# Eight-core decoder trunk: x, x1 and x2 transposed by SyncE's transfers instead of by TensorE

**Profiler page.** The page is one execution under the profiler, slowest core; times in us unless marked ns, Lnnn a source line. Parts: engine busy times, 40 slices in busy tenths (PEclk is TensorE's granted clock), DMA queues, the critical chain, the costliest instruction groups (busy, mean ns, idle before and its releaser), DMA issues.

```text
span 2554.3 us, 43147 instructions; the slowest of 8 cores (2541.8 to 2554.3 us)
## 1 busy us (share of the span) xinstructions
PE 2485.0 (97%) x14008; PEld 1208.9 (47%) x14008; DVE 1249.1 (49%) x2049; ACT 868.4 (34%) x1922; POOL 468.9 (18%) x650
## 2 busy tenths in 40 slices
PE   6999999999998799999999999999999999999998
PEld 3544444444444344544544544444444445445553
DVE  1241414233233555655756655756755656557414
ACT  2221212121214225525526425335245255155120
POOL 3001111111010211312402312312212213113000
PEclk9999999999999899999999999999999999999999
DMA  9959656363747764466654454553543544544431
GB/s 163 167 129 233 150 96 131 57 139 54 146 74 210 211 206 157 162 192 200 198 205 135 139 209 133 178 174 125 190 157 133 182 149 158 182 138 155 148 116 58
DMA packets 132407, 391.83 MB, mean 153 GB/s; under 512 B 20272, under 2 KB 41008, under 8 KB 130096
## 3 DMA queue, kind: packets, MB, share of 16 engines
q1 hardware_dynamic: 114000, 338.60, 40.6%
q0 software_dynamic: 18192, 50.47, 14.0%
HBM read 359.92 MB, written 98.83 MB: 180 GB/s over the span
## 4 chain that ended last, share of the span: by engine, by line
PE 95%; DMA 2%; SPq 1%; issue 0%; ACT 0%; DVE 0%; POOL 0%; POOLq 0%; ACTq 0%; DVEq 0%
PE ps L505 46%; PE ps L533 25%; PE ps L570 7%; PE ps L606 5%; PE ps L690 4%; PE ps L511 2%; PE ps L623 1%; DMA R<-w13a 1%; SPq L1669 1%; PE ps L634 1%; PE ps L558 1%; PE ps L550 1%; PE ps L581 1%; DMA R<-win_b 1%; DMA R<-w13a_b 1%; PE ps L542 0%
## 5 line engine op out<-in xcount | busy, mean ns | idle before, releaser
L505 PE MATMUL ps<-XT,R 128*128 128x512 bf16 x5632 | 1263.5, 380 | 33.9 <-DMA R<-w13a_b 19.0
L505 PEld LDWEIGHTS ps<-XT,R 128*128 128x128 bf16 x5632 | 544.9, 98 | 675.0 <-issue 48.4
L533 PE MATMUL ps<-W,HT 128*128 128x512 bf16 x2816 | 621.7, 379 | 0.0
L1134 DVE TENSOR_TENSOR HT<-SIL,ps 128x512 bf16<-128x512 f32 x352 | 242.2, 688 | 483.5 <-PE ps L505 297.9
L533 PEld LDWEIGHTS ps<-W,HT 128*128 128x128 bf16 x2816 | 272.6, 98 | 315.8
L1131 DVE SCALAR_TENSOR_TENSOR SIL<-SIL,ps 128x512 f32<-128x512 f32 x198 | 135.9, 686 | 373.8 <-PE ps L505 285.5
L1146 DVE SCALAR_TENSOR_TENSOR XR<-ps,XR 128x512 f32<-128x512 f32 x198 | 132.2, 687 | 247.5 <-PE ps L533 164.3
L845 ACT ACTIVATE SIL<-ps 128x512 f32<-128x512 f32 x154 | 92.1, 598 | 410.6 <-PE ps L505 410.5
L843 ACT ACTIVATE SIL<-ps 128x512 f32<-128x512 f32 x198 | 119.0, 601 | 287.1 <-PE ps L505 286.1
L1383 POOL TENSOR_TENSOR lnst<-lnst,cc 128x1 f32<-128x1 f32 x99 | 26.8, 271 | 921.7 <-DVE lnst L1152 921.7
L570 PE MATMUL ps<-XM,R 128*128 128x512 bf16 x832 | 187.4, 379 | 0.0
(11 more groups left out here) (198 smaller groups left out, 2016.1 us busy)
## 6 DMA issues: line engine op xcount, KB each, us to landing
R<-w13b_b SPq DMA_DIRECT2D x176, 512.0 KB, 3.7
R<-win_b SPq DMA_DIRECT2D x99, 512.0 KB, 4.2
x_d<-XR SPq DMA_DIRECT2D x66, 512.0 KB, 5.4
XR<-x_d SPq DMA_DIRECT2D x66, 512.0 KB, 4.6
R<-w13a_b SPq DMA_DIRECT2D x41, 512.0 KB, 4.9
R<-wout_b SPq DMA_DIRECT2D x36, 512.0 KB, 4.5
XR<-xin SPq DMA_DIRECT2D x33, 512.0 KB, 6.3
y<-XR SPq DMA_DIRECT2D x33, 512.0 KB, 2.9
```

Source lines behind the costliest of these rows:

```text
L505: x = e.matmul(ps[pr + i][:], lhsT=R4[:, sl, kc, i * 128:(i + 1) * 128], rhs=XT[:, kc, :], start=(kc == 0), stop=(kc == 7))
L533: x = e.matmul(ps[b][:], lhsT=hTs[u > 0][:, j, :] if m == S else HT[:, j, m * 128:(m + 1) * 128], rhs=W2[:, j * 1024 + h * 512:j * 1024 + ...
L1134: e.tensor_tensor(out=HT[:, j, :], in0=SIL[j % 2][:], in1=ps[pr + 1][:], op=ALU.mult).then_inc(v_f.h, v_f.t((u, j)))
```

**Timings so far.**

- median of 3 runs: 2555.67 us
- profiled execution: 2555.85 us, span of its slowest core 2554.3 us
- PE busy: 2485.0 us, 97% of the span
- DVE busy: 1249.1 us, 49%
- ACT busy: 868.4 us, 34%
- chain that ended last: PE 95%, DMA 2%, SPq 1%
- granted TensorE clock: 0.994 to 0.995 on all cores
- DMA packets: 391.83 MB, mean 153 GB/s

**Reference program.**

```python
x = LN1(ALPHA * x + 0.5 * SwiGLU_1(x))          # 1024 -> 2 x 2816 -> 1024
x = LN2(ALPHA * x + mixer(x) @ w_out)           # window attention heads and HGRN2 heads
x = LN3(ALPHA * x + 0.5 * SwiGLU_2(x))
...
def _swiglu(x, w13, w2):
    gate, up = jnp.split(x @ w13, 2, axis=-1)
    return (jax.nn.silu(gate) * up) @ w2
```

**Patch.** For tiles 1 to 7, x is cast by GpSimd's transfers from DRAM to DRAM (xb_d), and four transposing transfers of SyncE, 128 rows each, bring it into XT once the last gate-up group has read XT. x1 and x2 are cast as before by ScalarE into XB, stored as bf16 rows (x1b_d, x2b_d), and read back transposed into XM and XT. XM is laid out as XT is, so all matmuls that read it index it differently, and the copies of the mixer's output into XM write it with a stride. TensorE's blocks of transposes for these tiles and ScalarE's copies behind them are gone; x of tile 0 and of the sample rows is still transposed by TensorE. The other hunks index XM in the new layout in the same way.

```diff
         for m in range(4):
             b = g + 23 + 2 * m
-            if u < 7:
-                at(b, ("xt", u + 1, m))
+            if u < 7 and m == 0:
+                at(g + 22, ("xt", u + 1))
             at(b, ("R", u, m))
             if u < LASTU or m < 3:
                 at(b + 1, ("N", u, m))
...
-    x1T_d = scratch("x1T_d", [9, 128, 4, 1024])
-    x2Ts_d = scratch("x2Ts_d", [128, 1024])
+    xb_d = scratch("xb_d", [4096, D])
+    x1b_d = scratch("x1b_d", [NT, D])
+    x2b_d = scratch("x2b_d", [NT, D])
...
-    XM = sb("XM", [128, 4, 8, 128], BF16)
+    XM = sb("XM", [128, 8, 512], BF16)
...
             if j == 0:
-                for m in range(4):
-                    e.wait_ge(a_e.h, a_e["xt", u, m])
                 if u == 0:
-                    e.wait_ge(a_e.h, a_e["xt", 0, S])
+                    for m in range(5):
+                        e.wait_ge(a_e.h, a_e["xt", 0, m])
+                else:
+                    for m in range(4):
+                        e.wait_ge(d_xt[m].h, d_xt[m][u])
                 if u == LASTU:
                     e.wait_ge(d_xts.h, d_xts[0])
...
-        def x1t(u, m):
-            b = nb(("X", u, m), (a_e, ("X", u, m)))
-            e.wait_ge(a_c.h, a_c["C", u, m])
-            src = XB[XBN["C", u, m] % 2]
-            for kc in range(8):
-                x = e.transpose(psb[b][:, kc * 128:(kc + 1) * 128], src[:, kc * 128:(kc + 1) * 128], identb[:])
-            x.then_inc(p_t.h, p_t.t(("X", u, m)))
-
-        def x2t(t, m):
-            b = nb(("X2", t, m), (a_e, ("X2", t, m) if t == TS else ("xt", t + 8, m)))
-            e.wait_ge(a_c.h, a_c["C2", t, m])
-            src = XB[XBN["C2", t, m] % 2]
-            for kc in range(8):
-                x = e.transpose(psb[b][:, kc * 128:(kc + 1) * 128], src[:, kc * 128:(kc + 1) * 128], identb[:])
-            x.then_inc(p_t.h, p_t.t(("X2", t, m)))
 
...
-                x = e.matmul(ps[b][:], lhsT=R4[:, sl, kc, col * 128:(col + 1) * 128], rhs=XM[:, :, kc, :], start=(kc == 0), stop=(kc == 7))
+                x = e.matmul(ps[b][:], lhsT=R4[:, sl, kc, col * 128:(col + 1) * 128], rhs=XM[:, kc, :], start=(kc == 0), stop=(kc == 7))
...
             src = xres(("R" + it[0][1:],) + it[1:])
             e.wait_ge(v_l.h, v_l["n", "R" + it[0][1:], it[1], it[2]])
             if n >= 2:
-                prev = [k for k, i in XBN.items() if i == n - 2][0]
-                e.wait_ge(p_t.h, p_t[("X" + prev[0][1:],) + prev[1:]])
+                e.wait_ge(d_xo[n % 2].h, d_xo[n % 2][n - 2])
             elif n == 0:
                 e.wait_ge(p_t.h, p_t["xt", 0, S])
             e.copy(out=XB[n % 2][:], in_=src[:]).then_inc(a_c.h, a_c.t(it))
@@ -875,24 +854,6 @@
...
-        def stage(it):
-            n = XON[it]
-            e.wait_ge(p_t.h, p_t[it])
-            if n >= 2:
-                e.wait_ge(d_xo[n % 2].h, d_xo[n % 2][n - 2])
-            e.copy(out=xo(it), in_=psb[bk(*it)][:]).then_inc(a_e.h, a_e.t(it))
-
-        def x1t(u, m):
-            stage(("X", u, m))
-
-        def x2t(t, m):
-            if t == TS:
-                stage(("X2", t, m))
-            else:
-                e.wait_ge(p_t.h, p_t["X2", t, m])
-                e.copy(out=XT[:, :, m * 128:(m + 1) * 128], in_=psb[bk("X2", t, m)][:].rearrange("p (k t) -> p k t", k=8)).then_inc(
-                    a_e.h, a_e.t(("xt", t + 8, m)))
...
         def tr(t, m):
             e.wait_ge(p_m.h, p_m["tr", t, m])
-            e.copy(out=XM[:, m, :, :].rearrange("p k t -> p (k t)"), in_=psb[bk("tr", t, m)][:]).then_inc(a_m.h, a_m.t(("tr", t, m)))
+            e.copy(out=XM[:, :, m * 128:(m + 1) * 128], in_=psb[bk("tr", t, m)][:].rearrange("p (k t) -> p k t", k=8)).then_inc(a_m.h, a_m.t(("tr", t, m)))
...
+        def x_rows(u):
+            if u >= 3:
+                e.wait_ge(d_xb[u % 2].h, d_xb[u % 2][u - 2])
+            e.dma_start(out=xb_d[512 * u:512 * u + 512, :], in_=xin[512 * u:512 * u + 512, :]).then_inc(d_xb[u % 2].h, d_xb[u % 2].t(u))
...
             for s in range(30):
                 if u < 6 and s == 1:
-                    e.wait_ge(p_t.h, p_t["xt", u, 3])
-                    for m in range(4):
-                        x_cast(u + 1, m)
+                    x_rows(u + 1)
...
+        def xt(u):
+            e.wait_ge(p_f.h, p_f[u - 1, "s" if joint(u - 1) else "u", 21])
+            e.wait_ge(d_xb[u % 2].h, d_xb[u % 2][u])
+            for m in range(4):
+                r = 512 * u + 128 * m
+                e.dma_start_transpose(out=XT[:, :, m * 128:(m + 1) * 128], in_=xb_d[r:r + 128, :]).then_inc(d_xt[m].h, d_xt[m].t(u))
+
         def x1t(u, m):
-            it = ("X", u, m)
-            n = XON[it]
-            e.wait_ge(a_e.h, a_e[it])
-            dst = x1T_d[TS, :, 0, :] if m == S else x1T_d[u, :, m, :]
-            e.dma_start(out=dst, in_=xo(it)).then_inc(d_xo[n % 2].h, d_xo[n % 2].t(n))
+            n = XBN["C", u, m]
+            r = row0(u, m)
+            e.wait_ge(a_c.h, a_c["C", u, m])
+            e.dma_start(out=x1b_d[r:r + 128, :], in_=XB[n % 2][:]).then_inc(d_xo[n % 2].h, d_xo[n % 2].t(n))
+
+        def c2(t, m):
+            n = XBN["C2", t, m]
+            r = row2(t, m)
+            e.wait_ge(a_c.h, a_c["C2", t, m])
+            e.dma_start(out=x2b_d[r:r + 128, :], in_=XB[n % 2][:]).then_inc(d_xo[n % 2].h, d_xo[n % 2].t(n))
 
         def x2t(t, m):
-            if t == TS:
-                it = ("X2", TS, 0)
-                n = XON[it]
-                e.wait_ge(a_e.h, a_e[it])
-                e.dma_start(out=x2Ts_d, in_=xo(it)).then_inc(d_xo[n % 2].h, d_xo[n % 2].t(n))
-
-        steps = {"L": load_row, "S": s1, "S2": s2, "X": x1t, "X2": x2t}
+            if t < TS:
+                n = XBN["C2", t, m]
+                r = row2(t, m)
+                e.wait_ge(p_f.h, p_f[t + 7, "u", 21])
+                e.wait_ge(d_xo[n % 2].h, d_xo[n % 2][n])
+                e.dma_start_transpose(out=XT[:, :, m * 128:(m + 1) * 128], in_=x2b_d[r:r + 128, :]).then_inc(d_xt[m].h, d_xt[m].t(t + 8))
+
+        steps = {"L": load_row, "S": s1, "S2": s2, "xt": xt, "X": x1t, "C2": c2, "X2": x2t}
...
         def x1_load(t):
-            u = 0 if t == TS else t
-            if t == TS:
-                e.wait_ge(p_t.h, p_t["xt", 6, 3])
-                k = XON["X", 0, S]
-                e.wait_ge(d_xo[k % 2].h, d_xo[k % 2][k])
-                e.dma_start(out=XM[:, 0].rearrange("p k t -> p (k t)"), in_=x1T_d[TS, :, 0, :]).then_inc(d_xm.h, d_xm.t(t))
-            else:
+            if t != TS:
                 pt = TS if t == 0 else t - 1
                 e.wait_ge(p_m.h, p_m["w", pt, 0 if pt == TS else 3, 1])
-                for m in range(4):
-                    k = XON["X", u, m]
-                    e.wait_ge(d_xo[k % 2].h, d_xo[k % 2][k])
-                e.dma_start(out=XM[:].rearrange("p m k t -> p (m k t)"), in_=x1T_d[t].rearrange("p m f -> p (m f)")).then_inc(d_xm.h, d_xm.t(t))
+            for m in range(1 if t == TS else 4):
+                n = XBN["C", 0 if t == TS else t, S if t == TS else m]
+                e.wait_ge(d_xo[n % 2].h, d_xo[n % 2][n])
+                r = row2(t, m)
+                e.dma_start_transpose(out=XM[:, :, m * 128:(m + 1) * 128], in_=x1b_d[r:r + 128, :]).then_inc(d_xm[m].h, d_xm[m].t(t))
 
...
                 if u == 14 and s == 28:
-                    k = XON["X2", TS, 0]
-                    e.wait_ge(d_xo[k % 2].h, d_xo[k % 2][k])
+                    n = XBN["C2", TS, 0]
+                    e.wait_ge(d_xo[n % 2].h, d_xo[n % 2][n])
                     e.wait_ge(p_m.h, p_m["w", 7, 3, 1])
-                    e.dma_start(out=xTs[1].rearrange("p k t -> p (k t)"), in_=x2Ts_d).then_inc(d_xts.h, d_xts.t(0))
+                    e.dma_start_transpose(out=xTs[1], in_=x2b_d[4096:4224, :]).then_inc(d_xts.h, d_xts.t(0))
                 for name, *a in PLAN[u][s]:
```

More of the change, by code:

```diff
@@ L220, in program @@
     XBN = numbered(("C", "C2"))
-    XON = {it: n for n, it in enumerate(it for it in numbered(("X", "X2")) if it[0] == "X" or it[1] == TS)}
     def din(name, shape):
@@ L351, in program @@
     rs = Region(C0)
-    XST = R[:, rs.o:rs.o + 4096].rearrange("p (m f) -> p m f", m=4)
     KC = rs.b(16, 128)
@@ L393, in program @@
     xTs = [LNB2[:, 2816:3840].rearrange("p (k t) -> p k t", k=8), R[:, C0 + 2816:C0 + 3840].rearrange("p (k t) -> p k t", k=8)]
-    XOA = [LNB2[:, 1024 * i:1024 * (i + 1)] for i in range(2)]
-    XOB = [R[:, PB0 + 1024 * i:PB0 + 1024 * (i + 1)] for i in range(2)]
     WF = LNB[:, 1024:1536]
     WB = LNB2[:, 3072:3584]
-    XSTA = XM[:].rearrange("p m k t -> p m (k t)")
-    XMt = XM
+    XSTA = XM[:].rearrange("p k t -> p (k t)").rearrange("p (m f) -> p m f", m=4)
     def sig(name, step=1):
@@ L418, in program @@
     d_xo = [sig(f"d_xo{i}", 16) for i in range(2)]
-    d_xm = sig("d_xm", 16)
+    d_xb, d_xt = [sig(f"d_xb{i}", 16) for i in range(2)], [sig(f"d_xt{i}", 16) for i in range(4)]
+    d_xm = [sig(f"d_xm{i}", 16) for i in range(4)]
     d_xts = sig("d_xts", 16)
@@ L459, in vaug @@
```

(68 more changed lines are left out.)

**Effect.** Change in run time: -1.5%.

The changed kernel takes 2516.93 us (median of 4 runs, 2513.4 to 2520.97) against 2554.74 us before (median of 3, 2554.25 to 2555.67). The ratio is 0.9852, 95% interval 0.9837 to 0.9868: 1.5% faster, clear of noise and within 2%. Ratios and times of kernels here leave out the executions in which one die ran at a lower granted clock.

The account below looks back on a forecast made before the run. TensorE, busy 97% of the span, was taken to bound the kernel. Removed transposes (about 42 us) and copy waits (8.1 us) made 50 us and about 2506 us; some 8 us of new waits gave 2515 us, between 2497 and 2610.

Parts of the forecast that it names:

- The main cause: On TensorE, all tiles concerned: 94 removed blocks of eight transposes at 0.45 us each come off the end, about 42 us.
- The waits for the copy of x: At unit starts: TensorE's 8.1 us of waits for ScalarE's copy of x behind a unit's last transposes go too.
- The store and transposing load of the last x2 tile: End of a mixer unit: store (4.1 us) and load should just fit before some 2218, with some 10 us spare.
- The new waits: Mixer units: row loads stand behind stores and transposes in SyncE's in-order queue; some 8 us, 1 us a mixer unit.
- The way it might have ended slower: Mixer units: transposing loads at 8 us each need 64 us where about 30 are open; about 2630 us; slower by over 2%: 0.22.

**Why the prediction was right, and where one term of it was too small.**

The forecast was 2515 us, and 2516.93 us was measured. It said that TensorE ends last and that time taken from it comes off the end; it put 42 us on the removed transposes, 8 us on ScalarE's copies of x at the start of a unit, and 8 us of new waits against them.

**The main cause: TensorE no longer executes 94 blocks of eight transposes, 0.45 us each.** Its busy time fell from 2485.0 to 2447.2 us. With those transposes put back, reading only the identity and read by nobody, busy time was 2487.8 us and the kernel took some 25 us more; units 1 to 5 took 17.9 us more for 40 blocks, again 0.45 us each. ScalarE's copies stayed away in that run, so they are not the main cause. The step stands, and so does its size.

**The waits for the copy of x, 8 us: right.** They stood at 8.1 us before and are gone. With x of tiles 1 to 6 put back on TensorE and ScalarE they were 8.1 us again, and the kernel took 2527.8 to 2532.9 us.

**The store and transposing load of the last x2 tile fit, with 10 us to spare: right that they fit, with less to spare.** The load could be issued only at 2174.53 us, 7.0 us after its store, for which 4.1 us had been put down. It lands in 4.5 us by the median and is needed at 2183.1 us, so some 4 us were left. No matmul waited for XT.

**The new waits, 8 us or 1 us a mixer unit: the right mechanism, too small a term.** The argument was that SyncE works in order and that row loads would stand behind its transposes. They do: issuing four transposing loads of x1 kept SyncE's queue for 8.68 us where one plain load had taken 0.39 us, and one of x2 came on top; the row load behind them was issued 9.5 us later in its unit, VectorE waited 7.56 us for it instead of 0.68 us, and TensorE waited for a PSUM bank. Units 7 to 13 show 13.4 us of idle time on the slowest core, 1.9 us a unit, and none before. That was enough to take back all that the removed transposes gave there: 1268.3 us before, 1269.2 us after. The whole gain of the kernel comes from units 0 to 6 and, by 2.4 us, from the last two. With the same four loads spread over three slots and issued behind the row loads of these slots, units 7 to 13 took 1254.5 us and the kernel 2496.6 to 2499.9 us. So the order in SyncE's queue costs some 19 us of what the change could have given.

**Why the sum still came out: in part by luck.** The slowest cores before and after differ by 36.8 us. With the x1 loads spread TensorE is busy 2443.8 us, so the transposes are worth 41.2 us; with the 8.1 us of waits for the copy that is 49.3 us. Against this stand the 13.4 us of new idle time and 3.4 us by which the changed kernel is busy longer than the one with the loads spread: 16.8 us, twice what had been put down. The other 4.3 us are idle time that fell away elsewhere, above all 4.1 us in unit 6, where TensorE waits for weights. No step of the forecast had them, and they made up for half of the error.

A part of the 3.4 us is the granted clock. In the longest of the new waits TensorE stood still for 3.10 us, until 1268.54 us. From 1268.0 to 1271.4 us the granted clock was 0.50, its lower level (1.2 GHz), and the 44 matmuls behind the wait took 11.05 us, where 44 of the same line took 9.66 us at the higher level (core 1: us, busy us of each engine, PEclk, DMA share, GB/s; then the timeline):

```profile
1268.00:1271.40 3.40, 2.86 (x7) 1.05 (x8) 2.40 (x5) 0.00 (x0) 0.61 (x2) 0.50 0.33 108
```

```profile
1268.54 11.05 PE L528 MATMUL ps<-W,HT 128*128 128x512 bf16 x44 [3.10 <-DVE XR L1103]
```

Five of the eight cores have one or two such stretches of 3.4 us in units 7 to 13; before, and with the x1 loads spread, no core has one.

**The way it might have ended slower: a transposing load at several times the cost of a plain one.** It didn't happen in the transfers: they landed in 4.5 to 5.4 us by the median, where the kernel before had plain loads of the same size, 256 KB, that landed in 3.2 us (x2 of the sample rows) and 4.8 us (x1 of the sample rows). "TRN2 transpose DMAs are as fast as regular DMAs" (the Trainium skill, Advanced Engine Details and Errata, X-Bar Transpose (TRN2)): by these landings nearly so, while the issuing was far from it, at 1.2 us or more each against 0.32 us for a plain transfer by the median.

**What to carry to other kernels.**

When transposes move from the matmul engine to the transfer queue, price each new transfer twice: how long it takes to land, and how long it keeps the engine that issues it. Look in that engine's timeline for what stands behind it, above all small loads and stores that another engine is waiting for, and issue the long ones one at a time in the gaps. And compare the stretches of the kernel separately: a total that agrees with the forecast hid a stretch here in which the whole gain was lost and could be had back by an order of issue.

**What the runs showed of the hardware that was not expected.**

- A transposing load of 128 rows of 1024 bf16 keeps SyncE's queue 1.2 us at the least, 1.3 us (x2) to 1.9 us (x1) by the median and up to 5.6 us (one of x), against 0.32 us for a plain transfer. The loads of x1 (nanoseconds, least, median and most):

```profile
L1587 SPq DMA_TRANSPOSE XM<-x1b_d x33: 1217/1920/5017, 741.5 to 2163.3; - x33
```

  The Trainium skill (DMA: Bandwidth & Descriptors, Issuing engines are not separate DMA queues) says of the time that the issuing engine takes to start a DMA that it "is usually small relative to the DMA itself". For plain transfers the trace agrees, 0.32 us against 3.7 us to landing for a piece of w13b_b; for four transposing loads in a row it doesn't, with 8.68 us of issuing, 2.2 us each, against 5.4 us from issue to landing.
- The changed kernel moves 6% more bytes (415.84 MB against 391.83 MB) in 75% more packets (231136 against 132407); those under 512 B rose from 20272 to 119552. The DMA share of units 7 to 13 rose from 0.51 to 0.60. With the x1 loads in another place, at 0.59, TensorE's waits for VectorE were gone and its idle time there was 1.2 us: the extra packets by themselves held TensorE up by no more than that. VectorE still waited 25.9 us for rows of x_d, against 12.1 us before.
- Putting 40.6 us of transposes back on the busiest engine cost only some 25 us: in units 7 to 13 its idle time fell from 13.4 to 7.0 us. The idle time of that engine is no fixed cost; part of it is slack that work placed before the wait fills.
